# Other PSUM banks for the last gate-and-up steps and the scores, and gating matmuls placed one channel group later

## The edit

The last two gate-and-up steps of a turn (outside the two turns with the sample group) get banks 4/5 and 6/7 instead of any of the eight. During the scores, pairs 4/5 and 6/7 are both allowed, and the transposes may use banks 4 to 7. In `in_c` the four gating matmuls, and the DVE operation that reads them, stand behind the eight matmuls of the first channel group instead of ahead of them, which also changes the order in which banks are taken.

```diff
--- before.py
+++ after.py
@@ -605,10 +605,6 @@
         def in_c(t, m, pc, smp):
             rg, brg = pc
             FX, bFX = F[t % 2], [buf("F%d_%d" % (t % 2, j)) for j in range(4)]
-            b0, bb0 = take()
-            for j in range(4):
-                mm(b0[:, j * 128:(j + 1) * 128], F1[:, 4 + m, j * 128:(j + 1) * 128], wT[:, m, :], True, True,
-                   [b_F1[4 + m][j], buf("wT")], [bb0])
             bks = []
             if smp:
                 bs_, bbs = take()
@@ -616,10 +612,6 @@
             cx, bcx = take_scr()
             acc, bac = take_scr()
             us, bus = take_scr()
-            op("vector", lambda e: e.scalar_tensor_tensor(out=sg[:, 0:512].rearrange("p (s i) -> p s i", s=4), in0=b0.rearrange("p (s i) -> p s i", s=4),
-                                                          scalar=cs_sb[:, m, 7:8], in1=bsb[:, m:m + 1, :].to_broadcast([128, 4, 128]),
-                                                          op0=ALU.mult, op1=ALU.add),
-               reads=[bb0, buf("bsb"), buf("cs_sb")], writes=[bsg])
             for g in range(4):
                 bk, bb = take()
                 bks.append((bk, bb))
@@ -629,6 +621,14 @@
                     if smp:
                         mm(bs_[:, g * 64:(g + 1) * 64], w, FXs[:, kc, :], kc == 0, kc == 7, [buf("FXs"), brg], [bbs])
                 if g == 0:
+                    b0, bb0 = take()
+                    for j in range(4):
+                        mm(b0[:, j * 128:(j + 1) * 128], F1[:, 4 + m, j * 128:(j + 1) * 128], wT[:, m, :], True, True,
+                           [b_F1[4 + m][j], buf("wT")], [bb0])
+                    op("vector", lambda e: e.scalar_tensor_tensor(out=sg[:, 0:512].rearrange("p (s i) -> p s i", s=4), in0=b0.rearrange("p (s i) -> p s i", s=4),
+                                                                  scalar=cs_sb[:, m, 7:8], in1=bsb[:, m:m + 1, :].to_broadcast([128, 4, 128]),
+                                                                  op0=ALU.mult, op1=ALU.add),
+                       reads=[bb0, buf("bsb"), buf("cs_sb")], writes=[bsg])
                     op("scalar", lambda e, bk=bk: e.activation(out=cx[:, 2:514], in_=bk, func=AF.Copy), reads=[bb], writes=[bcx])
             (bgc, bbgc), (bgb, bbgb), (bu, bbu) = bks[1:]
             op("scalar", lambda e: e.activation(out=us[:, 0:512], in_=bu, func=AF.Copy), reads=[bbu], writes=[bus])
@@ -1055,14 +1055,22 @@
                     x_to_feat(subs[j - 1])
             if smp:
                 proj_resid(ss, pc, ss.F1, ss.bF1, 0)
-            f(NKF)
+            if smp or smp_f:
+                f(NKF)
+            else:
+                zone[0] = (4, 5)
+                f(1)
+                zone[0] = (6, 7)
+                f(1)
+                assert nf[0] == NKF
+                zone[0] = range(8)
             if t < NT - 1:
                 load_xT(t + 1)
             for n in {ST - 2: ("q0", "q1", "sk"), ST - 1: ("sv", "mo0", "mo1")}.get(t, ()) if ST > 3 else {ST - 1: SMP}.get(t, ()):
                 cast_ahead(n)
 
             d = down_half(prev, 0)
-            zone[0], pairs[0] = (6,) if smp_f else (6, 7), (4,)
+            zone[0], pairs[0] = ((6,), (4,)) if smp_f else (range(4, 8), (4, 6))
             pc = [use_piece("qk0"), use_piece("qk1")]
             scores(subs[0], pc)
             x_to_feat(subs[3])
```

## What the kernel has to compute

```python
z = x @ w_in
u, v, gb, gc, xin = split(z)                      # 512 columns each
v = layernorm(v)                                  # per head of 128
a = u * (w_s @ v + b_s)                           # mixed within blocks of 128 positions
cx = gc * xin
b = gb * causal_conv3(cx)
x = layernorm(ALPHA * x + concat(a, b) @ w_out)
p = softmax((x @ w_q) @ mem_k.T / 16)             # 4 heads, 256 memory tokens
x = layernorm(ALPHA * x + (p @ mem_v) @ w_mem_o)
f = (silu(x @ w_gate) * (x @ w_up)) @ w_down      # inner width 2816
x = layernorm(ALPHA * x + f)
```

## Where the time went without the edit

| what | value |
| --- | --- |
| median of 3 runs | 3440.57 us (3437.0 to 3442.65) |
| profiled execution | 3442.24 us |
| its slowest core's span | 3440.7 us (the others from 3410.1) |
| granted TensorE clock, that core | 0.984 of full speed |
| TensorE matmuls (PE) busy | 3246.6 us, 94% |
| VectorE (DVE) busy | 1948.8 us, 57% |
| ScalarE (ACT) busy | 898.6 us, 26% |

### Its profile

The page is one execution under the profiler, slowest core; times in us unless marked ns, Lnnn a source line. Parts: engine busy times, 40 slices in busy tenths (PEclk is TensorE's granted clock), DMA queues, the critical chain, the costliest instruction groups (busy, mean ns, idle before and its releaser), DMA issues.

```text
span 3440.7 us, 49391 instructions; the slowest of 8 cores (3410.1 to 3440.7 us)
## 1 busy us (share of the span) xinstructions
PE 3246.6 (94%) x16482; PEld 1531.5 (45%) x16808; DVE 1948.8 (57%) x3428; ACT 898.6 (26%) x1687; POOL 333.0 (10%) x355
## 2 busy tenths in 40 slices
PE   5687999999989999999999999999999999999998
PEld 2443444444444444445344444444444444444443
DVE  4453554755646467555465656656564665656453
ACT  1421323223122221322223223222322323232220
POOL 1111101101001010010000101000010100001000
PEclk9999999999999999999999999999999999999999
DMA  9899799578574745445345453545445354644443
GB/s 165 143 232 196 156 226 227 157 205 219 188 175 153 203 157 196 153 171 197 114 161 194 147 197 140 196 166 197 152 155 198 139 202 153 208 152 155 176 149 123
DMA packets 95751, 601.52 MB, mean 175 GB/s; under 512 B 10992, under 2 KB 13168, under 8 KB 35408
## 3 DMA queue, kind: packets, MB, share of 16 engines
q1 hardware_dynamic: 82272, 507.17, 41.9%
q0 software_dynamic: 11808, 87.17, 16.0%
q10 hardware_dynamic: 1424, 4.02, 0.4%
HBM read 620.58 MB, written 71.18 MB: 201 GB/s over the span
## 4 chain that ended last, share of the span: by engine, by line
PE 77%; DMA 8%; DVE 6%; issue 4%; ACT 3%; SPq 0%; POOL 0%; DVEq 0%; ACTq 0%; POOLq 0%
PE bank L332 75%; DMA ringA<-wpk 2%; DMA ringB<-wsc 2%; PE bank L530 2%; DVE st L567 2%; ACT Pf L690 1%; DVE mv L569 1%; ACT F L583 1%; DMA xbuf<-x_prompt 1%; DMA wsc<-ringA 1%; DMA fsc<-xbuf 1%; DMA ringA<-wsc 1%; DVE xbuf L803 1%; DVE nmx L687 1%; ACT L690 1%
## 5 line engine op out<-in xcount | busy, mean ns | idle before, releaser
L332 PE MATMUL bank<-feat,ringB 128*128 128x512 bf16 x5516 | 1250.0, 381 | 14.5 <-DMA ringB<-wpk 5.4
L332 PEld LDWEIGHTS bank<-feat,ringB 128*128 128x128 bf16 x5632 | 551.2, 98 | 676.8 <-issue 25.8
L332 PE MATMUL bank<-ringB,hT 128*128 128x512 bf16 x2627 | 609.6, 382 | 18.0 <-DMA ringB<-wsc 14.0
L778 DVE TENSOR_TENSOR hT<-bank,scr 128x512 bf16<-128x512 f32 x352 | 238.1, 690 | 497.2 <-PE bank L332 280.7
L332 PE MATMUL bank<-ringA,F 128*128 128x512 bf16 x1927 | 447.0, 382 | 28.2 <-DMA ringA<-wpk 17.2
L500 POOL TENSOR_TENSOR rs<-ve,mhalf 128x1 f32<-128x1 f32 (+1 forms) x195 | 219.7, 1127 | 2461.9 <-DVE ve L498 2444.0
L332 PE MATMUL bank<-feat,ringA 128*128 128x512 bf16 x1995 | 452.8, 380 | 5.2 <-DMA ringA<-wpk 2.6
L523 ACT ACTIVATE row<-xbuf 128x1024 bf16<-128x1024 f32 x128 | 135.3, 1057 | 1061.6 <-DVE xbuf L513 1061.6
L332 PEld LDWEIGHTS bank<-ringB,hT 128*128 128x128 bf16 x2696 | 260.4, 98 | 325.4 <-issue 29.5
L332 PE MATMUL bank<-ringA,feat 128*128 128x512 bf16 x1449 | 336.6, 383 | 45.4 <-DMA ringA<-wpk 19.9
L332 PEld LDWEIGHTS bank<-ringA,F 128*128 128x128 bf16 x1984 | 192.0, 98 | 249.6 <-issue 34.8
(11 more groups left out here) (118 smaller groups left out, 1834.3 us busy)
## 6 DMA issues: line engine op xcount, KB each, us to landing
ringB<-wsc SPq DMA_DIRECT2D x205, 1024.0 KB, 6.2
ringA<-wsc SPq DMA_DIRECT2D x103, 1024.0 KB, 7.5
ringA<-fsc SPq DMA_DIRECT2D x62, 1024.0 KB, 11.4
ringB<-wpk POOLq DMA_DIRECT2D x34, 1024.0 KB, 14.6
xbuf<-x_prompt SPq DMA_DIRECT2D x64, 512.0 KB, 9.3
y_prompt<-xbuf SPq DMA_DIRECT2D x64, 512.0 KB, 3.3
ringA<-wpk POOLq DMA_DIRECT2D x22, 1024.0 KB, 20.7
ringB<-wsc SPq DMA_DIRECT2D x25, 768.0 KB, 6.6
```

The lines of the kernel that those rows point to most:

```text
L332: op("tensor", lambda e: e.matmul(out, lhsT=lhsT, rhs=rhs, start=start, stop=stop), reads=reads, writes=writes)
L778: op("vector", lambda e: e.tensor_tensor(out=hT[:, f, :], in0=bu, in1=sg[:, 0:512], op=ALU.mult), reads=[bbu, bsg], writes=[b_hT[f]])
```

## Forecast, written ahead of the run

The prediction took the kernel to be bound by its matmuls between 700 and 3350 us, with short waits left. Savings of 11 + 9 = 20 us off 3440.6 gave about 3420 us, range 3410 to 3432.

## On the chip

The kernel now needs 0.67% less time.

| | before | after |
| --- | --- | --- |
| median of 3 runs | 3440.57 us | 3416.01 us (3415.8 to 3421.01) |
| ratio | | 0.9933, 95% interval 0.9919 to 0.9946 |
| span of the profiled execution, slowest core | 3440.7 us (core 6) | 3414.4 us (core 1) |
| medians of the two dies' spans | 3431.2 and 3430.0 us | 3399.6 and 3399.7 us |
| granted clock, slowest core | 0.984 | 0.978 |

The change made the kernel 24.6 us faster; 20 were predicted, in a range of 3410 to 3432. No engine has less work. (Some matmul records of the trace of before are missing, so PE's busy times of the two are not to be subtracted.) All times here are of executions in which neither die had the lower granted clock that some executions of every kernel but two show, with up to 17% more time.

What follows compares the result with a forecast made beforehand.

Steps and rivals of the forecast that it cites:

- Point one: First scores' 1.12 us wait for DVE hT: banks 4/5, 6/7 for the last two steps remove about all 11.2 us.
- the bank order followed: Last two gate-and-up steps: unrestricted 5 and 7, then 4 and 3; changed 5 and 4, then 7 and 6; 4/5 free 3.5 us earlier.
- Point two: Second scores' 0.73 us wait for ACT Pf, 8.9 us in all, stays; up to 9 us more if pairs alternated.
- Point three: Gating matmuls' 0.81 us wait for ACT F, covered by eight matmuls: 6.8 us and perhaps 2 more saved.
- The strongest rival: Waits return at second scores (0.73 to about 1.8 us) and later channel groups; about 3438 us; within 0.2% had chance 0.10.

## Looking back

### Why the prediction was right in its sum and wrong in its shares

**What the change brought, and the main cause.** The kernel went from 3440.6 to 3416.0 us because two short waits of a TensorE that otherwise runs nearly without gaps ended in nearly every turn: the gating matmuls' wait for the normalised features (ACT F) and the first scores' wait for the last SwiGLU product (DVE hT). Both ended through one part of the change, the gating matmuls behind the first channel group: with it alone an undisturbed turn of the loop over the tiles (the mean from turn 8 to turn 15, behind the sample group) takes 197.09 us, exactly as with the whole change, against 199.27 before, and the total ratio is 0.994 against 0.9933. The two effects of that part were then measured one by one: the place of the matmuls is worth 0.91 us per turn (198.36 with the matmuls moved and every bank as before), the shifted bank order that comes with it 1.16 (198.11 with that order alone, the matmuls in their old place), together 2.07 of 2.18; the other 0.11 is given to neither.

**Point one, the wait for DVE hT: the size right, the part credited with it wrong.** The prediction said that 1.1 us per tile goes because the last two gate-and-up steps are given banks 4/5 and 6/7. With those banks alone the wait does end (197.99 per turn). But in the whole change they have nothing left to end, since the shifted bank order ends it by itself. The step that failed is the bank order followed: it named 5 and 7, then 4 and 3 for the unrestricted choice. The programs' lists show that the kernel before gave its last step 6 and 4 in the turns that waited, gate half on 6 and up half on 4. With the gating part alone it is 4 and 2 there: bank 4 now has the gate half. The order predicted, 5 and 7, then 4 and 3, is nearly the one that the gating part brings, 5 and 7, then 4 and 2, and it was used to explain a wait of the old kernel.

The difference between the halves is visible in the trace. In one turn of the kernel before, whose first scores waited 1.12 us for DVE hT and started at 2045.08, these are ScalarE's Silu of the last step and VectorE's product:

```profile
2042.38 0.60 ACT L777 ACTIVATE scr<-bank 128x512 f32<-128x512 f32 x1 [2.86 <-PE bank L332]
```

```profile
2044.14 0.69 DVE L778 TENSOR_TENSOR hT<-bank,scr 128x512 bf16<-128x512 f32 x1 [2.76 <-PE bank L332]
```

The gate half is read from 2042.38 to 2042.98, while the up half's matmuls run; the up half is read until 2044.83, and the scores, whose first bank it is, start at 2045.08. With the gating matmuls moved and nothing else, the rows of ScalarE, VectorE and TensorE in the same turn are:

```profile
2037.68 0.60 ACT L777 ACTIVATE scr<-bank 128x512 f32<-128x512 f32 x1 [2.85 <-PE bank L332]
```

```profile
2039.44 0.69 DVE L778 TENSOR_TENSOR hT<-bank,scr 128x512 bf16<-128x512 f32 x1 [2.76 <-PE bank L332]
```

```profile
2039.10 3.62 PE L332 MATMUL bank<-ringA,feat 128*128 128x512 bf16 x16
```

The scores start at 2039.10, ahead of the product that VectorE still has to make (2039.44): that product now reads bank 2, and the scores' bank 4 was free at 2038.28, the end of Silu. The Trainium skill, Perfetto Trace Analysis, section Matmuls, asks that independent groups of matmuls rotate through the banks. Both kernels do rotate through all 8, and yet the half that fell on the next user's bank cost 1.16 us per turn here.

The prediction also took it that the banks that the two steps now ask for were released before. In turn 8, right behind the turns with the sample group, they were not. In the whole change TensorE waits there for a product read from bank 4, which the step before the last is given as its second bank:

```profile
1829.57 5.34 PE L332 MATMUL bank<-feat,ringB 128*128 128x512 bf16 x24 [1.63 <-DVE hT L778]
```

From VectorE's maximum over the first scores in turn 7 to the same row in turn 8 the whole change takes 217.6 to 218.2 us on the eight cores, the gating part alone 215.8 to 216.4. So the chosen banks, which bring nothing more in an undisturbed turn, cost near 2 us in this one.

**Point two, the wait for ACT Pf: right.** The prediction said that two allowed pairs bring nothing, because the choice falls on 4/5 each time, and that up to 9 us more would go if they alternated. The change without the second pair takes the same 197.09 us per turn; with forced alternation a turn takes 196.19. In total that run was at 3411 to 3413 us, so 5 us or less of the 9 were seen. The wait stands once per turn, at the second scores. The likely reason is the table load: only the first Exp of a turn has one (15 loads at this line in the whole span of 16 tiles). ScalarE in one turn of the kernel after, whose second scores start at 2040.94 after a wait of 0.73:

```profile
2036.85 1.28 ACT L690 ACT_TABLE_LOAD   x1 [5.84 <-DVE nmx L687]
2038.14 0.47 ACT L690 ACTIVATE Pf<-bank,nmx 128x256 f32<-128x256 f32 x1
```

The load takes 1.28 us and starts only once VectorE's maximum is there, and the fourth Exp then ends 0.7 us too late for the shared pair. The Trainium skill, ScalarE: Activation LUTs, section What ACT_TABLE_LOAD costs, gives about 1283 ns for it; the trace agrees.

**Point three, the gating matmuls: right, and a little small.** The prediction let eight matmuls, 1.7 us together, cover the wait for ACT F, and they do: it is gone from every turn behind the first tile. 9 us were expected of it, and the gating matmuls' waits for ACT F went from 16.0 to 6.6 us, with the rest in the first tile, as said. The place alone measured 0.91 us per turn, about 0.1 more than the row of 0.81.

**The strongest rival** was that the ended waits come back, at the second scores, whose wait would grow from 0.73 to 1.8 us, and at the later channel groups. With the matmuls moved and every bank as before, the turn was 0.91 us shorter, so the channel groups gave nothing back. The second scores' wait kept 0.73 us, because the whole chain from the first scores to the last Exp starts earlier by as much as they do.

**Why 24.6 and not 20.** The rows of waits add to 1.12 + 0.81 = 1.93 us in a turn, and the turns became 2.18 us shorter, 0.25 more. The second scores' wait shows the same: its row is 0.73, and ending it by alternating pairs was worth 0.90. The profile models the ends of matmuls, which may be why its rows fall short; no run shows that. With the turns' prices (0.91 for the wait for ACT F, and 2.18 - 0.91 = 1.27 for the other), the twelve ended waits for ACT F (16 before, 4 after) and the eleven for DVE hT that the kernel before had come to 12 x 0.91 + 11 x 1.27 = 24.9 us. In the profiled executions VectorE's maximum over the first scores comes 10.94 us earlier in turn 8 and 26.25 in turn 15, so 15.3 us come from the seven turns between them, as 7 x 2.18 has it. That the sum is so near to 24.6 is partly chance: late weights in the turns around the sample tile and the granted clock of the first 200 us (0.81 on the slowest core after, 0.91 on the one before) move single cores by several microseconds, and the medians of the dies fell by about 31.

### What to carry to other kernels

When buffers are chosen by "released longest ago", taking one buffer at another place moves every later choice: before crediting a gain to the part that was written for it, list the buffers that old and new program really choose, and run each part alone. The first scores' wait hung on which half of a product had been put into their bank, so give the next user the bank whose reader ends first. And where one core in eight sets the time and the gain is half a per cent, compare the length of an undisturbed turn of the loop; it repeated within a tenth of a microsecond from core to core, while the totals of one kernel moved by 5. Such a figure leaves out the turns that are not like the others: banks 4/5 and 6/7 for the last two steps, with nothing else of the change, saved 1.28 us in each undisturbed turn and lost 4.6 in the one behind the sample group.

### What the runs showed of the hardware

The totals of these kernels depend on single turns in a way that was not expected: the same program's cores differed by 31 us in the profiled execution before (3410.1 to 3440.7) and by 29 after (3385.6 to 3414.4), with the same length of an undisturbed turn within 0.09 us. And a short wait can cost more than its length: with banks 4/5 and 6/7 for the last two steps and nothing else of the change, TensorE stood idle for 2.67 us in turn 8, its granted clock was 0.50 (1.2 GHz) shortly after, and the next 32 matmuls took 8.75 us where they take 7.07 in the kernel before.
